# The final norm of the first block moves from VectorE to GpSimd, beside an earlier spread of row scales, on one core

**Profiler page.** The page is one execution under the profiler, slowest core; times in us unless marked ns, Lnnn a source line. Parts: engine busy times, 40 slices in busy tenths (PEclk is TensorE's granted clock), DMA queues, the critical chain, the costliest instruction groups (busy, mean ns, idle before and its releaser), DMA issues.

```text
span 1018.3 us, 16185 instructions
## 1 busy us (share of the span) xinstructions
PE 970.7 (95%) x6364; PEld 863.2 (85%) x6364; DVE 648.8 (64%) x1113; ACT 482.4 (47%) x822; POOL 35.1 (3%) x43
## 2 busy tenths in 40 slices
PE   5999899998998799989999999999999999999998
PEld 5999799888897588767999998887766689999886
DVE  5786976766346468866856565556666576665643
ACT  5559420363445465656633343535565563434331
POOL 2002000000000001400000000010000000000000
PEclk9989899999999999999999999999999999999999
DMA  9434330254544044513555565655423245655550
GB/s 333 141 125 135 101 128 2 83 186 166 196 156 171 1 145 155 166 42 87 162 185 187 172 199 168 205 165 168 162 87 124 68 140 170 199 168 190 181 186 21
DMA packets 106280, 148.27 MB, mean 146 GB/s; under 512 B 12548, under 2 KB 59328, under 8 KB 106096
## 3 DMA queue, kind: packets, MB, share of 16 engines
q1 hardware_dynamic: 104318, 145.61, 44.3%
q0 software_dynamic: 704, 1.77, 0.5%
q10 hardware_dynamic: 1202, 0.13, 0.1%
HBM read 146.03 MB, written 1.45 MB: 145 GB/s over the span
## 4 chain that ended last, share of the span: by engine, by line
PE 83%; DVE 9%; ACT 4%; issue 2%; DMA 1%; SPq 0%; DVEq 0%; ACTq 0%
PE ps L1800 23%; PE ps L1802 22%; PE ps L1801 22%; PE ps L1890 3%; DVE wlo L1110 3%; ACT whi L640 1%; PE ps L2006 1%; PE ps L2398 1%; DVE G L1256 1%; PE ps L2371 1%; PE ps L1926 1%; PE ps L2016 1%; PE ps L2011 1%; DMA raw<-in_a_w_in 1%; PE ps L2397 1%
## 5 line engine op out<-in xcount | busy, mean ns | idle before, releaser
L640 ACT ACTIVATE whi<-raw 128x1024 fp32r<-128x1024 f32 (+1 forms) x272 | 271.3, 1047 | 336.6 <-PE ps L1802 334.3
L1110 DVE TENSOR_TENSOR wlo<-raw,whi 128x1024 fp32r<-128x1024 f32 (+1 forms) x272 | 320.2, 1218 | 168.5 <-ACT whi L640 168.3
L1800 PE MATMUL ps<-xh,whi 128*128 128x256 f32 x1088 | 311.1, 286 | 1.6 <-DVE wlo L1110 1.6
L1801 PE MATMUL ps<-xl,whi 128*128 128x256 f32 x1088 | 308.3, 283 | 0.0
L1802 PE MATMUL ps<-xh,wlo 128*128 128x256 f32 x1088 | 308.3, 283 | 0.0
L1800 PEld LDWEIGHTS ps<-xh,whi 128*128 128x128 f32 x1088 | 209.2, 192 | 2.6 <-issue 1.9
L1801 PEld LDWEIGHTS ps<-xl,whi 128*128 128x128 f32 x1088 | 209.3, 192 | 0.1
L1802 PEld LDWEIGHTS ps<-xh,wlo 128*128 128x128 f32 x1088 | 209.2, 192 | 0.0
L1800 PE MATMUL ps<-whi,xh 128*128 128x512 f32 (+1 forms) x192 | 80.4, 419 | 5.8 <-DVE wlo L1110 5.5
L1802 PE MATMUL ps<-whi,xl 128*128 128x512 f32 (+1 forms) x192 | 75.6, 394 | 0.0
L1801 PE MATMUL ps<-wlo,xh 128*128 128x512 f32 (+1 forms) x192 | 75.4, 393 | 0.0
(11 more groups left out here) (383 smaller groups left out, 1279.6 us busy)
## 6 DMA issues: line engine op xcount, KB each, us to landing
raw<-in_l_w_gate SPq DMA_DIRECT2D x44, 512.0 KB, 3.9
raw<-in_l_w_up SPq DMA_DIRECT2D x44, 512.0 KB, 4.8
raw<-in_l_w_down SPq DMA_DIRECT2D x44, 512.0 KB, 4.7
raw<-in_l_w_in SPq DMA_DIRECT2D x36, 512.0 KB, 4.5
raw<-in_a_w_in SPq DMA_DIRECT2D x32, 512.0 KB, 4.7
raw<-in_w_kv SPq DMA_DIRECT2D x16, 512.0 KB, 4.7
raw<-in_b_w_in SPq DMA_DIRECT2D x16, 512.0 KB, 4.7
raw<-in_l_w_o SPq DMA_DIRECT2D x16, 512.0 KB, 4.4
```

The lines of the kernel that those rows point to most:

```text
L640: nc.scalar.activation(whi[:, g % HIGH, a], raw[:, g % RAW, a], ACT.Copy).then_inc(hi_done, 1)
L1110: nc.vector.tensor_tensor(wlo[:, g % LOW, a], raw[:, g % RAW, a], whi[:, g % HIGH, a].bitcast(F32), ALU.subtract).then_inc(lo_done, 1)
L1800: mm(o_, a_h, b_h, start=start, stop=False, skip_group_check=True)
L1801: mm(o_, a_h, b_l, start=False, stop=False, skip_group_check=True)
```

**Starting point.**

| | before |
|---|---|
| time, median of 3 | 1019.36 us (1019.09 to 1020.11) |
| time of the profiled execution | 1020.11 us |
| span of the profile | 1018.3 us |
| PE busy | 970.7 us (95%) |
| DVE busy | 648.8 us (64%) |
| ACT busy | 482.4 us (47%) |
| POOL busy | 35.1 us (3%) |
| mean granted TensorE clock | 0.988 |
| chain that ended last: PE, DVE, ACT, issue | 83%, 9%, 4%, 2% |

**Reference program.**

```python
def reference(...):
    x = first_block(x, ...)          # ends with: return rms_norm(x, final_norm_g)
    return second_block(x, ...)

def rms_norm(x, g):
    y = x * lax.rsqrt(jnp.mean(x * x, axis=-1, keepdims=True) + EPS)
    return y * g

# layer 0 of second_block
h = rms_norm_2(x, l0_attn_norm)
x = x + even_mixer(h, ...)           # latent (MLA) and stick-breaking attention
x = x + swiglu(rms_norm_2(x, l0_ffn_norm), ...)
```

**Patch.** The two `scalar_tensor_tensor` instructions of slot 36 on VectorE go. GpSimd takes two in-place `tensor_tensor` multiplications of the whole 128x2048 residual instead, by `r1` and by `gfin`, as soon as `r1` is there, and before its work on `k_rope`. TensorE makes `spread("nc")` one slot earlier (3 in place of 4), and VectorE copies it one slot earlier (4 in place of 5). `gfin` moves in SBUF into the group of tiles that later ones overlay. The split of one weight unit is written at slot 8 in place of slot 6; between the two places VectorE has no other work, and `U_KV + 1` was reached already in slot 5.

```diff
@@ -132,7 +132,6 @@
-        gfin = sb("gfin", [P, D])
         lay = ExitStack()
...
         bias_r = sb("bias_r", [P, HEADS, T], F32, lay)
+        gfin = sb("gfin", [P, D], F32, lay)
@@ -286,7 +286,7 @@
-        SPREAD_AT, LAT_T, KV_AT, Q_AT = 4, 5, 7, 11
+        LAT_T, KV_AT, Q_AT = 5, 7, 11
@@ -593,6 +593,10 @@
+            pool.wait_ge(S("gfin_in"), 16)
+            pool.wait_ge(*past("nfin", "root", 1))
+            link(nc.gpsimd.tensor_tensor(x[:], x[:], rms["nfin"][1].unsqueeze(2).to_broadcast([P, NT, D]), ALU.mult))
+            link(nc.gpsimd.tensor_tensor(x[:], x[:], gfin[:].unsqueeze(1).to_broadcast([P, NT, D]), ALU.mult))
             pool.wait_ge(S("trig"), 2)
@@ -1555,18 +1559,16 @@
-                if s == SPREAD_AT + 1:
+                if s == 4:
                     spread("nc")
-                if s == 36:
-                    for tt in range(NT):
-                        link(nc.vector.scalar_tensor_tensor(x[:, tt, :], x[:, tt, :], r1[:, tt:tt + 1], gfin[:], ALU.mult, ALU.mult))
                 if s == LAT_T + 1:
...
+                    lo_until(U_KV + 1)
+                if s == KV_AT + 1:
                     lo_until(U_SB1 + 1)
-                if s == KV_AT + 1:
@@ -2207,7 +2209,7 @@
-                if s == SPREAD_AT:
+                if s == 3:
                     spread("nc")
```

**Forecast.** The prediction took TensorE to bound the whole span, waiting for VectorE at the seam. It summed 1019.4 + 7.0 (GpSimd's hold) - 0.3 (later waits) = 1026.1 us, in a range of 1021.8 to 1028.3 us.

**Effect.** Slower: a run takes 1.0% more time than it did.

The changed kernel takes 1029.71 us (median of 4, 1028.60 to 1030.93), the kernel before 1019.56 us (1019.09 to 1020.11): 10.15 us slower, a ratio of 1.010 with a 95% interval of 1.0083 to 1.0117. The profiled execution of after took 1029.2 us with a span of 1027.0 us; its granted clock has a mean of 0.985 (0.988 before). The forecast was 1026.1 us in a range of 1021.8 to 1028.3, so the measured time lies above the range.

What follows compares the result with a forecast made beforehand.

Steps and rivals of the forecast that it cites:

- The mechanism of the hold: At the seam, GpSimd's instruction exclusively holds something VectorE's two-input instructions need: the first multiplication delays the second split, the next the r_c run.
- Nothing gained in slot 36: Slot 36: removing VectorE's two multiplications of 2.60 us saves nothing, as TensorE is busy 12.00 of 12.00 us around them.
- the price of the second multiplication: At the seam: each new GpSimd multiplication holds 2.62 x 2048 / 1536 = 3.5 us by size, together 7.0 us.
- late by VectorE's delay and no more: At the seam: the split of 389.57 us moves by 7.0 us, and TensorE moves with it.
- later waits to take back 0.3 us: After the seam: later waits hang on TensorE's progress and mostly shift along, with 0.3 us taken back.
- The earlier spread: At the seam: the earlier spread can't start before r_c and moves work of only a fraction of a us.

**Why the change cost 10 us, and what the forecast of 6.7 us had wrong.**

**The main cause.** GpSimd's two multiplications of the 128x2048 residual hold up VectorE just where TensorE waits for VectorE, at the seam between the blocks. From the start of the first of two weight splits there, VectorE's readout of the first product (`c_in`) comes after 13.00 us in place of 5.22 us. The pair of splits took 5.77 us in place of 2.36 (3.4 us more), and a VectorE instruction of two elements per partition took 4.53 us in place of 0.15 (4.4 us more): together 7.8 us. With both GpSimd instructions left out the kernel took 1019.13 us against 1019.72 us before; nothing else of the change costs or saves anything that can be measured. Another 2.0 us went where TensorE's clock was granted at half for some us: 0.8 us right behind the seam, for which the wait there is the cause, and 1.2 us some 55 us later, where the cause stays open.

**The mechanism of the hold was forecast, and holds.** The forecast said that the engine that starts first holds something that both need for its whole instruction, that the first multiplication slips in between the two splits, and that the second one stops the tiny instructions that make the row scales. Each shows in the trace. The matmul that needs the first split starts 1.37 us behind it in both kernels, so only the second split is late. VectorE's 4.53 us instruction ended 0.03 us after GpSimd's. GpSimd's first row of 4.57 us starts at 382.96 us, and the first split (1.23 us for one of this size where it stands alone) ends at about 384.07, so 1.1 us of the row are waiting. That two SBUF inputs are the condition shows in the kernel before: beside GpSimd's multiplication of 426.49 to 430.76 us an instruction with one input in PSUM took 0.95 us, its usual time, and the next one, with both in SBUF, 2.27 us in place of 0.69.

```profile
428.06 0.95 DVE L1613 SCALAR_TENSOR_TENSOR c_buf<-ps,c_buf 128x768 f32<-128x768 f32 x1
```

The Trainium skill, page "SBUF — State Buffer", section "Who interferes with whom", says the same: a VectorE instruction with two SBUF inputs and a GpSimd instruction that reads SBUF contend for a pair of ports that is locked exclusively, and the order of issue decides who waits. The trace agrees, with 4.53 us for an instruction of 0.15 us.

**Nothing gained in slot 36: right.** The forecast gave the 2.60 us that VectorE no longer spends on the norm in slot 36 no worth, as TensorE was busy 12.00 of 12.00 us around them. VectorE now idles 1.76 us there, and the kernel without the GpSimd work, which also lacks these instructions, is no faster than before (ratio 0.9995, 0.9985 to 1.0005).

**A term that was too small: the price of the second multiplication.** The forecast scaled both from one GpSimd row, 2.62 us for 128x1536 beside nothing, to 3.5 us each. That row multiplies by a value that is repeated along the innermost dimension, as the row scale `r1` is: the `r1` multiplication did take 4.57 us less 1.1 us of waiting, 3.5 us. The one by `gfin` reads two full rows of data, and takes 4.4 us, in second place in the changed kernel as in first place when it was alone there (the pair of splits was 4.39 us longer). So the hold is 3.4 + 4.4 = 7.8 us, not 7.0. The profile before had a row of the right kind, GpSimd's multiplications of two full operands of 128x512 (shortest, median and longest in ns):

```profile
L568 POOL TENSOR_TENSOR G<-G x4: 1288/1294/1302, 94.2 to 98.0; 128x512 f32<-128x512 f32 x4
```

That is 2.5 ns per element with the starting cost in it, against 1.7 ns of the row that was used, so by size 5.2 us at most: it brackets the 4.4 us from above. The Trainium skill, page "GPSIMD Engine Reference", section "3.1 Elementwise — side-by-side cycle accounting", has 4497 ns for a `tensor_tensor` addition of 2048 float32 values; the 4.4 us measured here for a multiplication agree. This term alone would not have missed: 1019.4 + 7.8 - 0.3 = 1026.9 us lies inside the forecast's range, which ended at 1028.3 us.

**The step that was missing, and the larger one: TensorE's clock.** The forecast took TensorE to be late by VectorE's delay and no more; its sum had no term for the clock. Behind a wait of 4.1 us, with 0.14 us of work between 392 and 396 us, TensorE ran at a granted clock of 0.50 and 0.68 in the next two windows of 4 us, 1.2 GHz for most of that time, where before it had 1.00. Filling the wait with matmuls that nobody needs kept the clock at 1.00; the next VectorE work behind the matmuls then came 0.8 us earlier although VectorE was as late as ever. That kernel took 1028.28 us in place of 1029.71 us, with intervals that overlap. A fall need not cost anything: with the `gfin` multiplication alone, where the longest wait was 2.3 us, the clock came down too (0.64 in one window), and the VectorE work behind it was late by the 4.4 us of the hold and no more.

**A second fall of the clock, without a cause shown.** In all three profiles with both multiplications, the clock also falls at about 436 to 444 us (0.57 in one window of the changed kernel), behind a wait of 2.0 us that the kernel before has as well, there at a clock of 1.00. In the changed kernel the delay is 8.6 us ahead of it and 9.8 us behind it, 1.2 us more, and it grows by 1.2 us in the other two as well. Keeping TensorE busy at the seam did not prevent it. With the `gfin` multiplication alone there is no fall at this wait but one 20 us later (0.57 at 456 to 460 us), and the delay grows from 4.4 to 5.3 us. In the two profiles without GpSimd's multiplications the clock is at 1.00 all through this stretch. So the later fall comes with the multiplications, but what leads from them to it was not isolated.

**The sum of the profiled executions.** 7.8 us of hold, 0.8 us of clock at the seam, and 1.2 us at the second fall make 9.8 us at VectorE's copy of the row scales ahead of the feed-forward, in the kernel before and in the changed one:

```profile
504.87 0.42 DVE L1199 COPY rbc<-ps 128x256 f32<-128x256 f32 x1 [1.89 <-PE ps L1906]
...
514.33 0.42 DVE L1203 COPY rbc<-ps 128x256 f32<-128x256 f32 x1 [1.90 <-PE ps L1908]
```

These are 121.65 and 131.49 us behind the first split. At the end 9.1 us are left (1027.0 - 382.84 = 644.2 us behind the first split, before 1018.3 - 383.22 = 635.1). The missing 0.8 us come back in one place, about 310 us behind the seam, where ScalarE waits for a small weight tile from a DMA:

```profile
692.76 0.31 ACT L1048 ACTIVATE wf_h<-wf 128x128 fp32r<-128x128 f32 x1 [1.83 <-DMA wf<-in_l_w_in]
...
701.39 0.31 ACT L1052 ACTIVATE wf_h<-wf 128x128 fp32r<-128x128 f32 x1 [1.01 <-DMA wf<-in_l_w_in]
```

The wait was 1.83 us before and 1.01 us in the changed kernel, but 1.80 to 2.00 us in the profiles of all four variants, so the short one looks like luck of this execution. With the spread put back, where it was 1.80 us, 10.3 us of delay at the feed-forward are 10.2 us at the end. The difference of the medians, 10.15 us, is nearer to the sum without that luck. The forecast had also counted on later waits to take back 0.3 us of its 7.0; outside this one place no profile shows any taken back.

**The earlier spread: right to give it nothing.** With the spread of the row scales put back by one slot the kernel took 1030.42 us (ratio 1.0103 against 1.010); TensorE then waits 6.4 us for the next split in place of 4.1 us for the row scales.

**What to carry to other kernels.**

GpSimd is not a free engine beside VectorE: before moving work there, look at what VectorE does in that stretch, and if it is a serial run with two SBUF inputs that TensorE waits for, add the whole GpSimd duration to the critical path, as here, where an instruction of 0.15 us lost 4.4 us, as much as a weight split did when it was the one held up. Price a GpSimd instruction from a row with the same kind of operands, not only the same size: a multiplication with one operand repeated innermost cost 1.7 ns per element here, one with two full operands 2.15 ns. And where a change makes TensorE wait in a stretch that was dense before, add a term for its clock: here 0.8 us right behind a new wait of 4.1 us and 1.2 us at a later fall, though nothing right behind a new wait of 2.3 us.

**What was new of the hardware.**

A VectorE instruction of 128x2 elements took 4.53 us beside a GpSimd instruction, 30 times its own length; what it lost, 4.4 us, is the length of GpSimd's multiplication. GpSimd's time for 2048 elements per partition depended on the form of an operand: 3.5 us with one repeated along the innermost dimension, 4.4 us without. After 4.1 us of waiting, TensorE's clock was granted at 0.50 for a whole window of 4 us, through 2.85 us of work, before it rose again. The same wait of 2.0 us was followed by a clock of 1.00 in the kernel before and of 0.57 in one window of the changed kernel.
